# Transposes of y and of the mixed rows ahead of the head's output steps in a hybrid attention block

### What is the reference?

```python
proj = jnp.einsum('bsd,de->bse', h, w_in[l])
a_u, a_v, a_z, b_q, b_k, b_v, b_z, i_q, i_k, i_w = split_cols(proj, IN_SIZES)
ya = spatial_gating(a_u, a_v, sgu_norm_gain[l], sgu_w[l], sgu_b[l])
yb = sparse_attention(q, k, b_v, qi, ki, wi)      # 8 heads of 64, top 256 of the keys per query
oa = rmsnorm(ya.reshape(bsz, seq, A_GROUPS, A_GROUP_DIM), ga).reshape(bsz, seq, A_WIDTH)
ob = rmsnorm(yb.reshape(bsz, seq, B_HEADS, B_KV_DIM), gb).reshape(bsz, seq, B_WIDTH)
mixed = jnp.concatenate([oa * jax.nn.silu(a_z), ob * jax.nn.silu(b_z)], axis=-1)
x = x + jnp.einsum('bse,ed->bsd', mixed, w_out[l])
```

### What does the change do?

In each head of the loop, `turn_y` and `mT` are issued ahead of that head's output steps instead of behind them. The steps per head change at two places: head 5 takes two instead of one, head 6 none instead of one. The first 14 heads keep their own numbers of steps, and the order is turned there too. The order in which the PSUM banks are taken, the work of the other engines and the arithmetic are the same.

```diff
-            STEPS = {7: 3, 0: 3, 1: 2, 2: 2, 3: 2, 4: 2, 5: 1, 6: 1}
+            STEPS = {7: 3, 0: 3, 1: 2, 2: 2, 3: 2, 4: 2, 5: 2, 6: 0}
             assert sum(STEPS.values()) == 2 * KB
@@
                     steps = STEPS[h]
                     if m < 8 + MIX_AT:
                         steps = STEPS_BZ[m] if m < len(STEPS_BZ) else 0
-                    for _ in range(steps):
-                        next(pending, None)
                     if h == YT_AT[0]:
                         turn_y(t, 0)
                     if h == YT_AT[1] and t > 0:
                         turn_y(t - 1, 1)
                     if h == MIX_AT and t > 0:
                         mT(t - 1, 0)
                         mT(t - 1, 1)
+                    for _ in range(steps):
+                        next(pending, None)
+                    if h == MIX_AT and t > 0:
                         pending = out_steps(t - 1)
```

### What did one profiled run look like?

The page is one execution under the profiler, slowest core; times in us unless marked ns, Lnnn a source line. Parts: engine busy times, 40 slices in busy tenths (PEclk is TensorE's granted clock), DMA queues, the critical chain, the costliest instruction groups (busy, mean ns, idle before and its releaser), DMA issues.

```text
span 592.0 us, 9061 instructions
## 1 busy us (share of the span) xinstructions
PE 560.3 (95%) x3038; PEld 478.4 (81%) x3038; DVE 448.8 (76%) x1134; ACT 372.1 (63%) x711; POOL 158.1 (27%) x252
## 2 busy tenths in 40 slices
PE   8999999999999999999997987999989899999987
PEld 7997888788788888878886876778878788888876
DVE  4885878998789989998792568888787878657631
ACT  5866777669976767889873546646545455555510
POOL 2750000124299966662200002012020010102020
PEclk9999999999999999999997996999989999999999
DMA  8723100112311121212122352020202001020122
GB/s 232 251 73 90 35 19 20 35 55 89 106 51 40 37 54 37 90 37 55 53 77 84 102 182 90 19 81 28 90 19 86 22 29 46 16 72 2 37 70 71
DMA packets 39981, 39.68 MB, mean 67 GB/s; under 512 B 6144, under 2 KB 28160, under 8 KB 39936
## 3 DMA queue, kind: packets, MB, share of 16 engines
q1 hardware_dynamic: 38896, 39.11, 21.8%
q10 hardware_dynamic: 1040, 0.00, 0.1%
HBM read 30.72 MB, written 8.39 MB: 66 GB/s over the span
## 4 chain that ended last, share of the span: by engine, by line
PE 76%; DVE 15%; ACT 3%; issue 3%; POOL 1%; DMA 1%; DVEq 0%; POOLq 0%; ACTq 0%
PE ps_proj L1041 37%; PE ps_proj L1207 11%; PE ps_proj L1177 5%; PE ps_lg L1069 5%; PE ps_lg L1068 5%; PE ps_tp L1162 4%; PE ps_lg L1207 2%; DVE w_lo L1347 2%; DVE cand L1439 2%; PE ps_tp L1200 1%; DVE lo_f L1648 1%; PE ps_lg L1018 1%; DVE rank L1428 1%; DVE xT_lo L1658 1%; PE ps_tp L1058 1%
## 5 line engine op out<-in xcount | busy, mean ns | idle before, releaser
L1041 PE MATMUL ps_proj<-w_hi,xT_hi 128*128 128x512 f32 (+1 forms) x432 | 165.1, 382 | 2.1 <-DVE w_lo L1347 2.1
L1041 PE MATMUL ps_proj<-w_lo,xT_hi 128*128 128x512 f32 (+1 forms) x432 | 161.8, 375 | 0.0
L1041 PE MATMUL ps_proj<-w_hi,xT_lo 128*128 128x512 f32 (+1 forms) x432 | 161.6, 374 | 0.0
L889 ACT ACTIVATE ps_lg<-score,cand 128x768 f32<-128x768 f32 (+2 forms) x96 | 95.9, 999 | 10.2 <-DVE cand L1439 10.2
L1041 PEld LDWEIGHTS ps_proj<-w_hi,xT_hi 128*128 128x128 f32 x432 | 81.9, 190 | 15.5 <-DVE w_lo L1347 3.1
L1041 PEld LDWEIGHTS ps_proj<-w_lo,xT_hi 128*128 128x128 f32 x432 | 81.8, 189 | 15.1
L1041 PEld LDWEIGHTS ps_proj<-w_hi,xT_lo 128*128 128x128 f32 x432 | 82.0, 190 | 12.3
L943 ACT CAST xT_hi<-ps_tp 128x512 fp32r<-128x512 f32 (+3 forms) x96 | 43.9, 483 | 69.6 <-PE ps_tp L1162 69.3
L1658 DVE TENSOR_TENSOR xT_lo<-ps_tp,xT_hi 128x512 fp32r<-128x512 f32 (+3 forms) x96 | 50.8, 553 | 35.0 <-ACT xT_hi L943 34.6
L711 POOL TENSOR_TENSOR yz<-hi_f,lo_f 128x512 f32<-128x512 f32 x8 | 10.3, 1286 | 189.8 <-DVE hi_f L1675 142.1
L1162 PE MATMUL ps_tp<-ident,lo_f 128*128 128x128 f32 x288 | 45.1, 279 | 10.8 <-DVE hi_f L1675 6.1
(11 more groups left out here) (173 smaller groups left out, 1127.1 us busy)
## 6 DMA issues: line engine op xcount, KB each, us to landing
stage<-in_w_in_dram SPq DMA_DIRECT2D x48, 256.0 KB, 2.7
x_in<-in_x_dram SPq DMA_DIRECT2D x8, 512.0 KB, 5.8
lo_f<-in_x_dram SPq DMA_DIRECT2D x7, 512.0 KB, 4.1
out_dram<-lo_f SPq DMA_DIRECT2D x7, 512.0 KB, 3.5
q_scratch<-nat SPq DMA_DIRECT2D x8, 256.0 KB, 2.0
q_in<-q_scratch SPq DMA_DIRECT2D x8, 256.0 KB, 3.5
stage<-in_w_out_dram SPq DMA_DIRECT2D x8, 256.0 KB, 2.6
z_scratch<-nat SPq DMA_DIRECT2D x8, 256.0 KB, 2.0
```

The lines of the kernel that those rows point to most:

```text
L889: act.activation(ps_lg[i % 2][:, 0:keys(t)], score[:, sc_off[t]:sc_off[t] + keys(t)], ACT.Sign, bias=cand[:, t:t + 1].bitcast(F32), scale= ...
L1041: mm = pe.matmul(ps_proj[u % 2][:, 0:n], a[:, k, rows], b[:, k, 0:n], start=(k == 0 and i == 0), stop=(k == KB - 1 and i == 2))
```

### How fast was the old version?

| what | before |
|---|---|
| median of 3 runs | 593.01 us (591.93 to 594.25) |
| profiled execution, own time | 593.83 us |
| its span | 592.0 us |
| TensorE (PE) busy | 560.3 us, 95% |
| VectorE (DVE) busy | 448.8 us, 76% |
| ScalarE (ACT) busy | 372.1 us, 63% |
| GpSimd (POOL) busy | 158.1 us, 27% |
| mean granted TensorE clock | 0.983 |

### What was predicted before the run?

The prediction took TensorE as the busiest engine, though not alone, with transposes waiting on VectorE's y rows. Gains of 2.6 and 0.5 us less 1.0 us lost, about 2.1 us off 593.0, gave 590.9 us, range 587.5 to 594.5.

### Did it help?

The edit cost 0.89% of the run time.

The changed kernel takes 597.52 us (median of 5 runs, 596.95 to 599.01); the kernel before takes 591.93 us (5 runs, 590.04 to 594.25). The ratio is 1.0089, with a 95% interval of 1.0063 to 1.0115: slower by 3.7 to 6.8 us. The profiled execution of the changed kernel took 596.95 us by its own time.

What follows compares the result with a forecast made beforehand.

Steps and rivals of the forecast that it cites:

- the prediction's terms for them: Turns of y issued earlier: 0.5 us gained at head 1, 1.0 us lost to bank waits over 15 turns.
- the y rows come late because VectorE is late: Probability transposes' wait for VectorE's y rows: an output step ahead fills about 0.65 us in each of tiles 4 to 7, 2.6 us.
- earlier turns give 0.5 us at head 1: At head 1, where VectorE waited for the y transposes, turning y earlier gains perhaps 0.5 us.
- the turn's new wait: Turns lose cover and wait for their bank: some 0.3 us at head 1, 0.1 at head 5, 1 us over 15 turns.
- The way named as the strongest on the other side: All 15 turns wait 0.4 us or more for yT's copy or bank (6 us), 0.5 us returned: 598.5 us; slower's chance 0.13.

### Why was the prediction wrong?

The prediction was 590.9 us, slightly faster; the kernel became 0.89% slower (interval 0.63% to 1.15%).

**The main cause.** With the turns of y issued ahead of their head's output steps, TensorE has nothing to do while the PSUM bank for the turn is still being read out. In tiles 4 to 7 that bank holds the first probability transposes of the head before, and it comes free only after they are done, ScalarE has cast them (0.59 us) and VectorE has subtracted (0.70 us). At head 5 of tile 6 this takes from 515.30 us, the first transposed block's weight load, to 517.52 us, the turn's: 2.22 us, of which the other transposes and the scores cover all but 0.69 us. Ahead of all turns the weight loads idled 8.2 us, against 0.9 us before. One output step takes 0.69 us: with the changed kernel's steps per head, but one step issued ahead of each turn, that idle time was 1.8 us and the kernel took 1.0001 of the time before (0.9982 to 1.0020). For the turns of the earlier tiles the copy of yT came last; for eight turns, those issued in tiles 4 to 7, the trace names the subtraction.

**What each half cost.** Against 592.18 us for the kernel before, the turns ahead alone took 594.58 us: 2.4 us more, where the prediction's terms for them (0.5 us gained, 1 us lost) add up to 0.5 us more. The moved step alone took 592.81 us: 0.6 us more, not clear of the noise, where 2.6 us less had been predicted. Both together cost 5.3 us, some 2.3 us more than the two halves added up; the timed runs alone barely separate that from noise, but the loop from head 2 of tile 2 on gives much the same by the traces: 4.28 us lost with both, 1.74 us with the turns alone and 0.15 us with the steps alone, so 2.39 us beyond the sum.

**That the y rows come late because VectorE is late, and that a step put ahead of their wait fills it: right, but the gain was too large.** With the moved step alone (two steps at head 5, none at head 6, the turns left behind them), the wait for the y rows at head 5 of tile 6 went from 1.25 to 0.57 us, and heads 4 and 5 of tiles 4 to 7 became 1.73 us shorter in all; 2.6 us had been predicted. What the step had covered at head 6 was put at nothing: in tiles 2 and 3 the same move cost 1.17 us, and at heads 6 and 7 of the later tiles 0.61 us.

**That earlier turns give 0.5 us at head 1: wrong.** Heads 0 and 1 of tiles 4 to 7 became 1.13 us longer with the turns ahead (45.71 to 46.84 us), with or without the moved step. The wait of VectorE for the turn was shortened, and TensorE waited for the bank instead.

**That the turn's new wait is 0.3 us at head 1, 0.1 us at head 5 and 1 us over 15 turns: this is the term that failed.** By the weight loads it was 0.69 us at both heads of tile 6 and 8.2 us in all. By the matmul side, which idles for a shorter time, it was 0.40 us at both heads and 4.8 us in all, so at head 1 the one row was nearly right and the sum was not. Three things made it small. Half of a pair of subtractions that is shown as 1.16 us was taken as the end of the first, 0.58 us after its start; the first takes 0.70 us by itself, and the turn started 0.84 us after its start. TensorE was taken to be ready at 497.01 us, when the next step's first matmul had started, though the weight load for it started at 496.84 us. And rows for one tile were in hand for fifteen turns, and the sum wasn't made over them: the idle weight load ahead of a turn was 0.98 us in tile 4 and 0.59 us in tile 7.

The way named as the strongest on the other side, 0.4 us or more at every turn and 598.5 us, came within 1 us of the 597.5 us measured, in part by luck. The turns' waits were there, but the y rows' wait gave back far more than the 0.5 us allowed for it (8.1 to 1.0 us), while the waits of the mixed rows, which it doesn't name, added 3.2 us.

**The two gains don't add up, and the mixed rows were left out.** At heads 5 and 6 TensorE has three places where it waits for another engine: ahead of the turn of y, ahead of the last transposes of head 5 (for the y rows), and ahead of the mixed rows' transposes. There are two output steps to put there. The kernel before has one in the first and one in the third; the changed kernel has both in the second, none in the others. There the wait for the y rows nearly vanishes (8.1 to 1.0 us), but the other two open, and the mixed rows' idle time goes from 2.1 to 5.3 us, of which the prediction said nothing. Added up over the three places, TensorE's weight loads idled 0.9 + 8.1 + 2.1 = 11.1 us before and 8.2 + 1.0 + 5.3 = 14.5 us after. Heads 4 and 5 of tiles 4 to 7 show it (with the waits of head 6 that follow them): 35.49 us before; 33.76 us with the steps moved alone; 35.63 us with the turns ahead alone; 36.39 us with both. The gain of one half is lost with the other on top of it. In tiles 2 and 3 no probability transposes waited for the y rows, so a moved step had nothing to fill, and it only bared the mixed rows: 1.17 us lost with the steps moved alone, 1.55 us with both. This is why the halves alone measured 1.0043 (1.0022 to 1.0064) and 1.0013 (0.9993 to 1.0032) and both together 1.0089.

The Trainium skill ("Perfetto Trace Analysis", Optimization Strategy) reads a gap that repeats on the busy engine as a sign that there may not be enough SBUF or PSUM for the next tile. The trace agrees in kind: eight turns wait for the release of one of two banks. That a third bank would remove the wait was not tried.

**What stays open.** The loop from head 2 of tile 2 on accounts for 4.28 us of the 3.7 to 6.8 us. Whether the turns in the first two tiles cost more isn't settled, as that part of the kernel differs by 2.05 us between two executions of the same instructions. Casting the first group ahead of the copy of yT, meant to free the bank sooner, left the changed kernel at 1.0072 (1.0046 to 1.0099), but it moved the cast by only 0.05 us and so decides nothing on the bank. That the bank, and not something else ahead of the turn, sets the wait is read from the trace, which names the subtraction; what a run shows is that a step ahead of the turn takes the loss away.

### What carries over to other kernels?

Work that fills no wait of its own, such as the steps of a projection, is a stock of cover: before moving it, list every wait of the busy engine in that stretch and see which of them loses cover, not only which one gains. Where transposes take turns in two banks, an instruction issued right behind the transposes and the scores still meets the read-out of its bank; here one step of 0.69 us ahead of it was enough for the time, and none cost 0.9% together with the rest. A wait that vanishes in the trace is no gain until the waits behind it on the same engine are read as well.

### What did the runs show of the hardware?

The granted clock can fall in one execution and stay in another with nearly the same waits: after a stretch of 4 us with TensorE half idle, at a mean clock of 0.94, it was 0.64 over the next 4 us in the profiled execution of the kernel before, which cost 1.50 us, and stayed at 1.00 in a kernel with the same instructions there. One such dip hid 1.50 us of the 4.6 us by which the two profiles would differ without it.
